# Norming heads in batches of four, and where the work beside it stands

### What does this kernel compute?

```python
def rms_norm(x, g):                        # over the last axis
    return x * rsqrt(mean(x * x) + 1e-6) * g

# heads of 128 values: 4 pairs of query heads and 4 pairs of key heads in the mixer,
# then 2 pairs of queries and 2 pairs of keys in the cross-attention
q, k = rms_norm(q, qnorm), rms_norm(k, knorm)

# memories: 256 rows of 2048, normed by row; one gain and one product per layer
k, v = rms_norm(mem, mem_norm) @ wk, rms_norm(mem, mem_norm) @ wv

# NSA layer
q = rope(h @ w[:, 0:1536]) * 128 ** -0.5
gates = sigmoid(h @ w[:, 1536:1572])       # 36 columns
```

### What was edited?

The heads' inverse root (Ln, then Exp) is done for four pairs at a time: four squares and sums, four Ln, four Exp, into a buffer of four. In each step the square now precedes the high parts of the units beside it. Sums of heads go to four banks. Memory rows are turned one pair of tiles at a time, with the LEAD units between; ScalarE writes x_high and VectorE x_low. For the second memory VectorE squares the rows, ScalarE takes their root with Ln and Exp in the first batch, and the load of these rows is issued before the weights of cross_v, no longer after them. In the NSA layer the 36 gate columns are multiplied ahead of the queries, the small products of the compressed keys stand later among the units, and two units of nsa_zq precede the attention. New semaphores, and the shift of a wait on one operand from nsa_q to nsa_gate, are left out below.

```diff
@@ -77,7 +77,7 @@
              ("cmp_hid_k", 1, 1, 8, 256), ("cmp_hid_v", 1, 1, 8, 256),
-             ("nsa_q", 3, 3), ("nsa_gate", 1, 1, 4, 36), ("nsa_zq", 3, 3), ("nsa_qm", 1, 1), ("nsa_zm", 1, 1),
+             ("nsa_gate", 1, 1, 4, 36), ("nsa_q", 3, 3), ("nsa_zq", 3, 3), ("nsa_qm", 1, 1), ("nsa_zm", 1, 1),
              ("out1", 4, 4)]
...
@@ -266,6 +268,15 @@
+        BATCH = 4
+
+        def batches(pairs, units):
+
+            starts = pairs[::BATCH]
+            return [(n, side_by_side(part, BATCH + 1)) for n, part in zip(starts, side_by_side(units, len(starts)))]
+
+        head_roots = heads_scratch[:, 0:BATCH * 512].rearrange("p (b n) -> p b n", b=BATCH)
+
...
@@ -338,10 +349,12 @@
         LEAD = 4
-
+        LEAD_FROM = (0, 0, 0, 1, 2, 2, 3, 4, 4)
+
+        ROPED = 2
         HID = ("cmp_hid_k", "cmp_hid_v")
-        IDX_ROWS_STEP, ROWS_STEP = 9, 5
+        IDX_ROWS_STEP = 9
...
@@ -356,7 +369,7 @@
         TOKENS_FIRST = ("attn_v", "cross_v", "mem_v0", "mem_v1", "nsa_gate")
-        NEW_OPERAND = {"cross_k": "cross_mem", "mem_k0": "mem0", "mem_k1": "mem1", "nsa_q": "nsa"}
+        NEW_OPERAND = {"cross_k": "cross_mem", "mem_k0": "mem0", "mem_k1": "mem1", "nsa_gate": "nsa"}
         BESIDE_NSA = units_of("nsa_zq", "nsa_qm", "nsa_zm")
...
@@ -430,13 +441,14 @@
                 sp.dma_start(tokens, mem_rows).then_inc(tokens_in, 16)
-            stream("attn_v", columns(w_in, 6144), load_memory)
+            stream("attn_v", columns(w_in, 6144))
+            load_memory()
             w_mem = a["w_mem_kv_2"].rearrange("l k n -> (l k) n")
             stream("cross_k", columns(a["wk_x"].rearrange("l k n -> (l k) n"), 0))
-            stream("cross_v", columns(a["wv_x"].rearrange("l k n -> (l k) n"), 0))
             sp.dma_start(tokens, mem2_rows).then_inc(tokens_in, 16)
+            stream("cross_v", columns(a["wv_x"].rearrange("l k n -> (l k) n"), 0))
             stream("mem_k0", columns(w_mem[0:D, :], 0))
...
@@ -473,8 +485,8 @@
             w_b3 = w_b.rearrange("(k p) n -> p k n", p=P)
+            stream("nsa_gate", lambda n, j: w_b3[:, 4 * j:4 * j + 4, 1536:1572])
             stream("nsa_q", columns(w_b, 0))
-            stream("nsa_gate", lambda n, j: w_b3[:, 4 * j:4 * j + 4, 1536:1572])
             stream("nsa_zq", columns(w_b, 1572))
...
@@ -652,21 +664,21 @@
-            def turn_rows():
-
-                for n in range(KT // 2):
-                    m = turned[0]
-                    if m >= 3:
-                        pe.wait_ge(rows_kept, m - 2)
-                    for c in range(2):
-                        for h in range(TH):
-                            mm = pe.transpose(bank[5 + m % 3][:, c * T + h * P:c * T + h * P + P],
-                                              tokens[:, h, (2 * n + c) * P:(2 * n + c) * P + P], ident[:, :])
-                    mm.then_inc(rows_turned, 1)
-                    turned[0] += 1
+            def turn_row(n):
+
+                m = turned[0]
+                if m >= 3:
+                    pe.wait_ge(rows_kept, m - 2)
+                for c in range(2):
+                    for h in range(TH):
+                        mm = pe.transpose(bank[5 + m % 3][:, c * T + h * P:c * T + h * P + P],
+                                          tokens[:, h, (2 * n + c) * P:(2 * n + c) * P + P], ident[:, :])
+                mm.then_inc(rows_turned, 1)
+                turned[0] += 1
             pe.wait_ge(tokens_in, 16)
-            turn_rows()
+            for n in range(KT // 2):
+                turn_row(n)
...
@@ -684,13 +696,13 @@
-            def head_sum(pairs):
-                for n in pairs:
-                    pe.wait_ge(head_squares, n + 1)
-                    if n >= 2:
-                        pe.wait_ge(head_root, n - 1)
-                    pe.matmul(bank[4 + n % 2][:, :], ones[:, :], head_sq[:, n % 2, :], start=True, stop=True)\
-                      .then_inc(head_sums, 1)
+            def head_sum(n):
+
+                pe.wait_ge(head_squares, n + 1)
+                if n >= BATCH:
+                    pe.wait_ge(head_logs, n - BATCH + 1)
+                pe.matmul(bank[4 + n % BATCH][:, :], ones[:, :], head_sq[:, n % 2, :], start=True, stop=True)\
+                  .then_inc(head_sums, 1)
...
@@ -869,25 +881,27 @@
-                for k, beside in enumerate(side_by_side(units, len(pairs) + 1)):
-                    for name, u in beside:
+                for first, steps in batches(pairs, units):
+                    for k, beside in enumerate(steps):
+                        for name, u in beside:
+                            one_unit(name, u)
+                        if k < BATCH:
+                            head_sum(first + k)
+
+            def turned_memory(units, scaled):
+
+                pe.wait_ge(rows_scaled, scaled)
+                for n in range(KT // 2):
+                    turn_row(n)
+                    for name, u in units[LEAD_FROM[n]:LEAD_FROM[n + 1]]:
                         one_unit(name, u)
-                    if k < len(pairs):
-                        head_sum(pairs[k:k + 1])
-
-            def turned_memory(units, scaled):
-
-                pe.wait_ge(rows_scaled, scaled)
-                turn_rows()
-                for name, u in units[:LEAD]:
-                    one_unit(name, u)
                 pe.wait_ge(rows_kept, turned[0])
-            pe.wait_ge(head_root, len(MIX_PAIRS))
+            pe.wait_ge(head_logs, len(MIX_PAIRS))
             turned_memory(BESIDE_DSA, 2)
...
@@ -1007,15 +1021,15 @@
-            beside = {3: turn_hidden, 6: second_layer, 9: swap_compressed,
-                      **{11 + 4 * n: (lambda n=n: swap_queries(n)) for n in range(6)}}
-            for n, (name, k) in enumerate(units_of("nsa_q", "nsa_gate")):
+            beside = {9: turn_hidden, 12: second_layer, 15: swap_compressed}
+            for n, after in enumerate((17, 19, 25, 27, 32, 33)):
+                beside[after] = lambda n=n: swap_queries(n)
+            for n, (name, k) in enumerate(units_of("nsa_gate", "nsa_q") + BESIDE_NSA[:ROPED]):
                 one_unit(name, k)
                     beside[n]()
-            pe.wait_ge(evacuated, PLAN["nsa_gate"].g0 + 1)
             pe.wait_ge(rope_done, len(ROPE_TURNS))
-            attend(range(NSA[0], MEM1[-1] + 1), BESIDE_NSA)
+            attend(range(NSA[0], MEM1[-1] + 1), BESIDE_NSA[ROPED:])
             product("out1", features_unit, operand, made=x_made["nsa_y"])
...
@@ -1113,24 +1127,47 @@
-            def heads(pairs, units, also={}):
-
-                first, end = pairs[0], pairs[-1] + 1
-                for k, beside in enumerate(side_by_side(units, len(pairs) + 1)):
-                    n, m = first + k, first + k - 1
-                    high(len(beside))
-                    if n < end:
+            def heads(pairs, units, rows=None):
+
+                for first, steps in batches(pairs, units):
+                    batch = range(first, first + BATCH)
+                    for n, beside in zip(batch, steps):
                         if n >= 2:
                            .then_inc(head_squares, 1)
-                    if m >= first:
-                        act.wait_ge(head_sums, m + 1)
-                        if m >= 2:
-                            act.wait_ge(head_normed, m - 1)
-                        inverse_root(rstd[:, m % 2, :], bank[4 + m % 2][:, :], HD).then_inc(head_root, 1)
-                    if k in also:
-                        also[k]()
+                        high(len(beside))
+                    for n in batch:
+                        act.wait_ge(head_sums, n + 1)
+                        if n >= BATCH:
+                            act.wait_ge(head_normed, n - BATCH + 1)
+                        act.activation(head_roots[:, n % BATCH, :], bank[4 + n % BATCH][:, :], ACT.Ln, scale=1.0 / HD,
+                                       bias=eps_col[:, 0:1]).then_inc(head_logs, 1)
+                    if rows == first:
+                        act.wait_ge(rows_squared, 3)
+                        then(act.activation(tok_rstd[:, 2:4], tok_rstd[:, 0:2], ACT.Ln, scale=1.0 / D,
+                                            bias=eps_col[:, 0:1]))
+                        act.activation(tok_rstd[:, 4:6], tok_rstd[:, 2:4], ACT.Exp, scale=-0.5).then_inc(rows_squared, 1)
+                    act.wait_ge(head_logs, first + BATCH)
+                    for n in batch:
+                        act.activation(head_roots[:, n % BATCH, :], head_roots[:, n % BATCH, :], ACT.Exp, scale=-0.5)\
+                           .then_inc(head_root, 1)
+                    high(len(steps[BATCH]))
+
+            turned = [KT // 2]
+
+            def rows_high_parts(cols):
+
+                for n in range(KT // 2):
+                    m = turned[0]
+                    act.wait_ge(rows_turned, m + 1)
+                    for c in range(2):
+                        t = 2 * n + c
```

(116 more changed lines are left out.)

### What did one profiled run look like?

The page is one execution under the profiler, slowest core; times in us unless marked ns, Lnnn a source line. Parts: engine busy times, 40 slices in busy tenths (PEclk is TensorE's granted clock), DMA queues, the critical chain, the costliest instruction groups (busy, mean ns, idle before and its releaser), DMA issues. The chain is left out here.

```text
span 2615.4 us, 45209 instructions
## 1 busy us (share of the span) xinstructions
PE 2424.9 (93%) x18299; PEld 2322.7 (89%) x18299; DVE 957.9 (37%) x1496; ACT 1057.4 (40%) x1282; POOL 2054.3 (79%) x1940
## 2 busy tenths in 40 slices
PE   6999999778997889999999999999889998999996
PEld 6989998557896789999999999999789988989896
DVE  5025661625253244022022031622635463255422
ACT  3344444374334433333333333334333434245532
POOL 6988994555786579899899899798788898666673
PEclk8999998898998899999999999999999999899998
DMA  5654432533453345555555555555354556333341
GB/s 179 194 164 143 152 111 78 182 129 97 145 178 113 98 135 187 193 178 182 189 177 184 187 177 186 166 184 177 101 174 159 167 177 210 117 114 114 113 162 49
DMA packets 206437, 400.30 MB, mean 153 GB/s; under 512 B 10434, under 2 KB 20932, under 8 KB 205252
## 3 DMA queue, kind: packets, MB, share of 16 engines
q1 hardware_dynamic: 206276, 397.99, 46.9%
HBM read 395.87 MB, written 2.10 MB: 152 GB/s over the span
## 5 line engine op out<-in xcount | busy, mean ns | idle before, releaser
L553 POOL TENSOR_TENSOR w_low<-ring,w_high 128x512 fp32r<-128x512 f32 (+2 forms) x1872 | 2044.6, 1123 | 516.6 <-ACT w_high L1056 502.9
L1056 ACT ACTIVATE w_high<-ring 128x1024 fp32r<-128x1024 f32 (+2 forms) x760 | 787.1, 1039 | 1410.0 <-PE bank L586 1383.1
L586 PE MATMUL bank<-x_high,w_high 128*128 128x256 f32 x4196 | 1214.5, 289 | 65.8 <-issue 27.4
L586 PE MATMUL bank<-x_low,w_high 128*128 128x256 f32 x4196 | 1199.6, 286 | 0.0
L586 PE MATMUL bank<-x_high,w_low 128*128 128x256 f32 x4196 | 1199.0, 286 | 0.0
L586 PEld LDWEIGHTS bank<-x_high,w_high 128*128 128x128 f32 x4196 | 818.6, 195 | 79.4 <-issue 45.8
L586 PEld LDWEIGHTS bank<-x_low,w_high 128*128 128x128 f32 x4196 | 818.9, 195 | 1.6 <-issue 1.4
L586 PEld LDWEIGHTS bank<-x_high,w_low 128*128 128x128 f32 x4196 | 817.7, 195 | 0.0
L586 PE MATMUL bank<-hidden,w_high 128*128 128x256 f32 x2048 | 368.8, 283 | 0.0
L586 PEld LDWEIGHTS bank<-hidden,w_high 128*128 128x128 f32 x2048 | 319.5, 192 | 0.0
L586 PE MATMUL bank<-hidden,w_low 128*128 128x256 f32 x1024 | 289.8, 283 | 0.0
(11 more groups left out here) (256 smaller groups left out, 1769.9 us busy)
## 6 DMA issues: line engine op xcount, KB each, us to landing
ring<-in_w_in SPq DMA_DIRECT2D x64, 1024.0 KB, 5.4
ring<-in_w_up SPq DMA_DIRECT2D x64, 1024.0 KB, 5.3
ring<-in_w_down SPq DMA_DIRECT2D x64, 1024.0 KB, 5.0
ring<-in_w_out SPq DMA_DIRECT2D x48, 1024.0 KB, 5.0
ring<-in_a_w_in SPq DMA_DIRECT2D x32, 1024.0 KB, 5.3
ring<-in_b_w_in SPq DMA_DIRECT2D x32, 1024.0 KB, 5.3
ring<-in_w_kv SPq DMA_DIRECT2D x24, 1024.0 KB, 5.1
ring<-in_w_mem_kv SPq DMA_DIRECT2D x16, 1024.0 KB, 5.1
```

The source lines that it names most:

```text
L553: last = pool.tensor_tensor(w_low[:, u % UNITS, part], ring[:, u // 2, first:first + n], w_high[:, u % UNITS, part], ALU.subtract)
L586: mm = pe.matmul(out, lhs, rhs, start=start and n == 0, stop=stop and n == 2, skip_group_check=True)
L1056: act.activation(w_high[:, u % UNITS, 0:n], ring[:, u // 2, r0 * g.width:r0 * g.width + n], ACT.Copy)\
```

### What were the times without the change?

| | us |
|---|---|
| median of 3 runs (2617.40 to 2617.88) | 2617.83 |
| the profiled execution, its time | 2617.64 |
| the profiled execution, its span | 2615.4 |
| TensorE matmul busy, of the span | 2424.9 (93%) |
| ScalarE busy | 1057.4 (40%) |
| GpSimd busy | 2054.3 (79%) |
| VectorE busy | 957.9 (37%) |
| TensorE waits for ScalarE's squares of heads, all | 24.0, 11 times |
| TensorE waits, turning rows, for x_low from VectorE, all | 15.9, 15 times |
| TensorE's longest wait ahead of the NSA attention | 4.7 |
| VectorE waits for the heads' inverse roots, 520 to 700 us | 51.6, 8 times |
| first transpose of the cross memory; of the pooling memory | 509.06; 601.87 |
| first sum of mixer heads on TensorE starts | 537.59 |
| high part of one unit on ScalarE | 1.04 to 1.06 |
| VectorE, two tiles from a bank to x_high; to x_low | 0.88; 0.88 |

### What was predicted before the run?

TensorE was taken to bound the kernel nearly everywhere, but ScalarE beside the mixer and cross heads and VectorE in turning rows; 2617.8 - 34 + 1 gave about 2584 us, range 2567 to 2599.

### Faster or slower?

The kernel now needs 1.4% less time.

The changed kernel took 2579.83 us (median of 4 runs, 2576.89 to 2582.43) against 2617.61 us for the kernel before beside it: a ratio of 0.9863, 95% interval 0.985 to 0.9875, so 1.4% faster, within the range. The profiled execution took 2576.89 us, its span is 2575.2 us, 40.2 us less than before.

A forecast was written before the change was run, and what follows sets the result against it.

The forecast's parts named there:

- these 23 us of loads: Heads' inverse roots: batches need 2 table loads for four pairs instead of 8, so 3 x 6 x 1.28 = 23 us leave ScalarE.
- ScalarE as the bound beside the heads: Mixer and cross heads: ScalarE needs 5.6 us a step and sets the pace; after batching the mixer heads are TensorE's.
- The second memory's load: Ahead of the cross_v weights: load waits for the last transposed rows, 10.2 + 5.5 us, giving 10 us of TensorE stall.
- Units between turnings: Memory rows: first turning with four units between takes 19 us; second gives 6, less 3 for ScalarE's late batch; third gives 5.
- The cross heads: Heads of the cross stage: 7 us gained, beside 5 us for that stage's rows.
- Gates first: NSA layer: the 4.7 us wait ahead of the attention goes, TensorE stalls about 6 us behind turned hidden rows; net about 1 lost.
- the second turning: Rows of the second memory: gives 6 us, less 3 because ScalarE's last batch delays it.
- the cross stage: Third memory's rows and cross heads: gives 5 us for its rows and 7 for its heads.

### Why was the prediction right, and where it was not?

**Main cause.** The kernel got 37.8 us faster above all because the inverse roots of heads were batched, which takes 18 table loads of 1.28 us off ScalarE (24 for the heads before, 6 after) in stages where it set the pace. With Ln and Exp alternating again inside the batches, all else kept, the trace had 20 loads more (25.7 us), and the kernel took 2605.35 us, 25.5 us more than 2579.83; beside the mixer heads it took 63.8 us and not 41.7. The prediction named these 23 us of loads and ScalarE as the bound beside the heads, and that was right. The Trainium skill, page "ScalarE: Activation LUTs", section "What ACT_TABLE_LOAD costs", gives about 1283 ns for a load: the trace agrees, with a mean of 1283 ns. The same section of the Trainium skill gives about 2.66 us for the whole switch with its drain; here the load started 0.03 us after the end of the activation before it (557.32 to 557.35, kernel before) and the next activation 1.29 us after the load did (538.01 to 539.30, kernel after), and the measurement decides. The section "Table sets: the hidden batching unit" of that page of the Trainium skill says to batch activation calls by set, and counts ln followed by exp as one load, since one set holds both. Here every change between Ln and Exp took a load of its own (44 before, 22 ahead of Ln and 22 ahead of Exp), so what paid was grouping by function, and again the measurement decides.

**Squares ahead of the high parts.** The prediction gave this no term. With the high parts made first again and batches kept, the kernel took 2592.77 us, 12.9 us more: TensorE's sums waited 22.4 us for squares, 11 times, against 3.7 us. By itself it did not carry the gain: with the loads back the mixer heads took 63.8 us although the squares came first, and 64.3 in the kernel before. What the order would bring there, with Ln and Exp still pair by pair, was not run.

**The load of the first memory: not seen.** The prediction spoke of the second memory's load and passed over the first's, whose rows moved from between to behind the attn_v weights. That line alone, put into the kernel before, gave 2608.43 us, 9.1 us less (5 to 11 by the interval of the ratio): a quarter of the whole gain. Before, ScalarE waited 11.25 us for weights behind those rows, and TensorE 7.41 us for ScalarE. A table of total waits showed it as one line of 7.4 us in a stretch that was taken for untouched.

**The second memory's load: mis-sized.** The step was that the rows (10.2 us) and the first weights behind them (5.5 us) land one after the other once the last rows are turned, for 10 us of stall. The rows were issued at 516.83 us and the first cross_v high part was made at 527.55 us, about when its weights landed (10.3 us after their issue): 10.7 us and not 15.7, with 2.35 us of it under a wait for the last rows and about 8 under the two units that TensorE still had. TensorE waited only 1.66 us for the second square, and 2.03 between the batches: 3.7 us where the prediction had 12. Adding two medians from issue to landing was the error: the weights were issued 0.4 us after the rows, and the first of them landed about 3 us behind the rows. So the first transpose to the second took 65.9 us and not 74, from 92.8.

**Units between turnings: wrong.** Turning with four units between was to take 19 us the first time, to give 6 us the second time, less 3 because ScalarE comes late from its batch, and 5 the third time. The first took 19.7 us (499.42 to 519.14); the second stage lost 0.7 us where 3 were to be won, and the third gained 4.5. But the interleaving was not what gained: with all turnings first and the units behind them the kernel took 2567.98 us, 11.9 us less, and the three stages were 7.4, 3.6 and 4.9 us shorter than in the kernel before, against 4.3, -0.7 and 4.5 with the units between. A unit that needs rows just turned, and a turning with nothing behind it to cover its latency, made TensorE wait 1.9 to 5.1 us each time. With VectorE alone on the rows, units between, the kernel took 2583.92 us, not clearly more than 2579.83; the split between the engines was not taken out with all turnings first, so what gained in these stages stays open.

**The cross heads: mis-sized.** They were to give 7 us and gave 4.3. Four units do not cover ScalarE's last batch: TensorE waits 5.94 us for the heads normed from it, as it waited 5.87 for the last pair before, and is busy 22 of the 28 us.

**Gates first: mis-sized.** The stall behind the turned hidden rows was predicted as 6 us and measured as 5.6. But the net of about 1 us was 8.7: with the order of before put back the kernel took 2571.17 us. The trace has the terms: the stretch to the attention grew by 8.9 us, in which stand the stall, two units that moved ahead (2.9 us each, 24 matmuls 0.12 us apart), and 2.0 us won at the wait ahead of the attention, which was to go and went from 4.7 to 2.7; together 9.4. The attention behind, with two units fewer beside it, gave back only 1.6 of their 5.8 us. Work moved out of a stage is worth what the stage gets shorter, not what the work costs.

In sum, the misses partly cancelled. Against the prediction, the profiled span has 9.7 us more gain from the first memory's load and 7.9 us more from the first rows and the mixer heads, whose stalls were counted too high; 3.7 us less from the second turning, 3.2 less from the cross stage and 6.3 less from the NSA layer: 4.4 us more in all. (The prediction's own sum, 2617.8 - 34 + 1, is 2584.8 and was put down as 2584.) That the median came within about 4 us of the forecast was luck in part: it is owed to opposite signs, not to each term.

### What carries over to other kernels?

Count an engine's table loads in the stages where it sets the pace, and group the functions. Then look at the order of its small work, with what another engine waits for put ahead of what merely keeps a buffer full: here that was worth 13 us once the loads were gone. Ask of every bulk load what stands behind it in its queue and who waits for that, also in stages that a change seems to leave alone. Before interleaving, ask whether each piece has its inputs ready and something independent behind it, and test it against the plain order: here one constant was worth 12 us, and the order of the gates 9. The two were not put back together.

### What did the runs show of the hardware?

The MLP and pooling stretch has the same instructions in all eight traces, yet took either about 1075 us or about 1079: 1078.8 (before, and with the load order alone), 1078.6 (alternating), 1078.7 (gates behind the queries) and 1078.9 (rows by VectorE), but 1075.0 (after), 1074.8 (high parts first) and 1074.9 (turnings first). The longest of TensorE's waits there with no releaser in the profile was 8.9 us before and 5.0 after. What decides it wasn't tried. It is why spans of single profiles here should not be compared to better than 4 us. The stretch holds 3.8 of the 40.2 us between the two spans, which may be why they differ by more than the 37.8 us between the medians; the profiled execution after is also the fastest of its four.

Four Ln of 128x512 in a row took 2.42 us, 0.6 each, where one alone took 0.69: activations back to back overlap a little. After TensorE's wait of 5.14 us at 571.92 its matmuls of 256 columns started 0.21 us apart and not 0.12: the lower of its two levels, 1.2 GHz. That unit took 5.25 us and not 2.9. So this wait cost more than its length.
